# Expert down projection of a mixture-of-experts decoder step in two blocks of 512 columns in place of four of 256

### What does this kernel compute?

```python
def _swiglu(h, wg, wu, wd):
    return (jax.nn.silu(h @ wg) * (h @ wu)) @ wd

def _moe(h, rw, rb, wg, wu, wd):
    logits = (h @ rw + rb).astype(F32)
    top_v, top_i = lax.top_k(logits, TOP_K)
    probs = jax.nn.softmax(top_v, axis=-1)
    comb = jnp.sum(jax.nn.one_hot(top_i, N_EXPERTS, dtype=F32) * probs[..., None], axis=-2)
    out = jnp.zeros_like(h)
    for e in range(N_EXPERTS):
        out = out + comb[..., e:e + 1] * _swiglu(h, wg[e], wu[e], wd[e])   # wg, wu: 1024 x 1408; wd: 1408 x 1024
    return out
```

### What was edited?

A down block is now 512 columns, a full PSUM bank. Its two chunks divide it by inner tiles: the first holds tiles 0 to 5 of the left 256 columns and 0 to 4 of the right, the second 6 to 10 and 5 to 10. Each such chunk arrives by two DMAs. Tile 5 is done in two products of 256 columns, the others in one of 512. Results are drained by halves, and orders around them move: `scatter(2)` behind the next expert's first projection on TensorE, `low(it + 1, 2)` ahead of `scattered(4)` and `scattered(5)` on VectorE.

```diff
-SMALLS_ODD = [..., "T3", "Sc0", "Sc1", "G1", "Sc2", ...]
+SMALLS_ODD = [..., "T3", "G1", "Sc0", "Sc1", "Sc2", ...]
...
+                    h, second = (c - N_UP) // 2, (c - N_UP) % 2
+                    dst, cut = mraw[c % MRAW], (5 if second else 6) * QTR
...
+                    sync.dma_start(dst[:, 0:cut], left).then_inc(mlanded[c % MRAW], 16)
+                    sync.dma_start(dst[:, cut:], right).then_inc(mlanded[c % MRAW], 16)
...
-                        if c > 8:
-                            result_high(c - 9)
+                        if c == 10:
+                            result_high(0)
...
-                    result_high(3)
+                    result_high(1)
...
-                        if c > 8:
-                            result_low(c - 9)
-                        if c > 9:
-                            scattered(2 * (c - 10))
-                            scattered(2 * (c - 10) + 1)
+                        if c == 10:
+                            result_low(0)
+                        if c == 11:
+                            for m in range(4):
+                                scattered(m)
...
-                    result_low(3)
+                    result_low(1)
+                    if not last:
+                        low(it + 1, 2)
                     scattered(4)
                     scattered(5)
-                    if not last:
-                        low(it + 1, 2)
                     scattered(6)
                     scattered(7)
...
-                pe.wait_ge(v_free, up_done(it, b - 2) if b >= 2 else down_done(it - 1, c))
+                pe.wait_ge(v_free, up_done(it, b - 2) if b >= 2 else down_done(it - 1, 3 if c else 1))
...
+                        for k in ks:
...
+                            if k == 5:
+                                o, w_h, w_l = slice(QTR * second, QTR * second + QTR), w_h[:, 5], w_l[:, 5]
+                            else:
+                                o, j = slice(0, 2 * QTR), k - 6 * second
+                                w_h, w_l = w_h[:, j:j + 7:6], w_l[:, j:j + 7:6]
+                            end = k == 5 + 5 * second
+                            pe.matmul(out[:, o], ht_hi[:, k], w_h, start=k == 0, stop=False)
+                            pe.matmul(out[:, o], ht_hi[:, k], w_l, start=False, stop=False)
+                            mm = pe.matmul(out[:, o], ht_lo[:, k], w_h, start=False, stop=end and bool(second))
...
-                    down(0, 0, last_tiles)
+                    down(8, range(0, 6))
                     transposed(3)
-                    down(1, 0, 4)
+                    down(9, range(5, last_tiles))
                     pe.wait_ge(small_free, small_no(r, p, e, "T3")[0] + 1)
-                    down(0, last_tiles, FT)
-                    down(1, 4, FT)
-                    scatter(0)
+                    down(9, range(last_tiles, FT))
                     if e and not last:
                         gather(*small_no(r, p, e, "G1"), 1)
-                    down(2, 0, FT)
+                    down(10, range(0, 6))
+                    scatter(0)
                     scatter(1)
...
-                    down(3, 0, FT)
-                    scatter(2)
+                    down(11, range(5, FT))
                     if not last:
...
                         projected(it + 1, 1 - e, 0)
+                    scatter(2)
                     scatter(3)
```

More of the change, by code:

```diff
@@ L72 @@
 assert MCHUNK == FT * QTR
-N_CHUNK = 12
+N_CHUNK, N_UP = 12, 8
 MRAW, MSPLIT = 4, 3
 BLK_TILES = [[k for k in range(FT) if b * BLK < P * (k + 1) <= (b + 1) * BLK] for b in range(4)]
-SMALLS_ODD = ["PS", "S", "T0", "T1", "T2", "G0", "T3", "Sc0", "Sc1", "G1", "Sc2", "Sc3", "G2", "G3", "Sc4", "Sc5", "Sc6", "Sc7"]
+SMALLS_ODD = ["PS", "S", "T0", "T1", "T2", "G0", "T3", "G1", "Sc0", "Sc1", "Sc2", "Sc3", "G2", "G3", "Sc4", "Sc5", "Sc6", "Sc7"]
 SMALLS_EVEN = [k for k in SMALLS_ODD if k[0] != "G"]
@@ L666, in item @@
                         sync.wait_ge(v_full, V.of[("wo", 1, KD - 1)][1] + 1)
-                    src = w_moe[c, u] if isinstance(u, int) else w_moe[c, bass.ds(u, 1)].rearrange("u p n -> p (u n)")
-                    sync.dma_start(mraw[c % MRAW][:, :], src).then_inc(mlanded[c % MRAW], 16)
+                    source = lambda c: w_moe[c, u] if isinstance(u, int) else w_moe[c, bass.ds(u, 1)].rearrange("u p n -> p (u n)")
+                    if c < N_UP:
+                        sync.dma_start(mraw[c % MRAW][:, :], source(c)).then_inc(mlanded[c % MRAW], 16)
+                        continue
+                    h, second = (c - N_UP) // 2, (c - N_UP) % 2
+                    dst, cut = mraw[c % MRAW], (5 if second else 6) * QTR
+                    left, right = (source(N_UP + 2 * h + q) for q in range(2))
+                    left, right = (left[:, 6 * QTR:], right[:, 5 * QTR:]) if second else (left[:, 0:6 * QTR], right[:, 0:5 * QTR])
+                    sync.dma_start(dst[:, 0:cut], left).then_inc(mlanded[c % MRAW], 16)
+                    sync.dma_start(dst[:, cut:], right).then_inc(mlanded[c % MRAW], 16)
             rounds(sync, lambda r: items(sync, r, item), ahead=lambda: sync.wait_ge(norm_summed, 2))
@@ L870, in high @@
             def high(it, c):
-                slot, loads = c % MRAW, 16 * (c // MRAW + 1) + 16 * (N_CHUNK // MRAW) * it
+                slot, loads = c % MRAW, 16 * (1, 2, 4)[c // MRAW] + 64 * it
                 act.wait_ge(mlanded[slot], loads)
@@ L1157, in square, with result_high @@
                         act.activation(sq_fin[:, k], x[:, k], ACT.Square).then_inc(sq_ready, 1)
-                    def result_high(q):
-                        if q == 0:
+                    def result_high(h):
+                        if h == 0:
                             act.wait_ge(small_free, small_no(r, p, e, "PS")[0] + 1)
-                        act.wait_ge(v_full, wide(it, 8 + q))
-                        act.activation(ym_hi[:, QTR * q:QTR * q + QTR], wide_bank[q][:, 0:QTR], ACT.Copy,
+                        act.wait_ge(v_full, wide(it, N_UP + 1 + 2 * h))
+                        act.activation(ym_hi[:, 2 * QTR * h:2 * QTR * h + 2 * QTR], wide_bank[h][:, :], ACT.Copy,
                                        scale=slot_w[:, 0:1]).then_inc(ym_hi_ready, 1)
@@ L1172, in item @@
                             hidden_high((c - 3) // 2)
-                        if c == 11 and e and not last:
-                            tokens_high(*small_no(r, p, e, "G1"), 1)
-                        if c > 8:
-                            result_high(c - 9)
+                        if c == 10:
+                            result_high(0)
+                            if e and not last:
+                                tokens_high(*small_no(r, p, e, "G1"), 1)
                         if c == 10 and last and isinstance(r, int):
@@ L1900, in hidden_low, with result_low @@
                             .then_inc(small_free, 1)
[L1902 to L1906, removed]
+                    def result_low(h):
+                        dve.wait_ge(ym_hi_ready, h + 1 + 2 * it)
+                        c = slice(2 * QTR * h, 2 * QTR * h + 2 * QTR)
+                        dve.scalar_tensor_tensor(ym_lo[:, c], wide_bank[h][:, :], slot_w[:, 0:1],
+                                                 ym_hi[:, c].bitcast(F32), ALU.mult, ALU.subtract).then_inc(v_free, 2)
                     def summed(k):
@@ L2323, in transposed, with down @@
                         mm.then_inc(small_full, 1)
[L2325 to L2333, removed]
+                    def down(c, ks):
+                        h, second = (c - N_UP) // 2, (c - N_UP) % 2
+                        if ks[0] == 5 * second:
+                            pe.wait_ge(lo_ready, parted(it, c))
+                            pe.wait_ge(v_free, up_done(it, 2))
+                        out = wide_bank[h]
+                        for k in ks:
+                            w_h, w_l = (w[c % MSPLIT][:, :].rearrange("p (j n) -> p j n", n=QTR) for w in (mw_hi, mw_lo))
+                            if k == 5:
[7 more added lines that the diff above has]
+                            mm = pe.matmul(out[:, o], ht_lo[:, k], w_h, start=False, stop=end and bool(second))
+                            if end:
+                                mm.then_inc(v_full, 1)
                     def scatter(q):
```

### What does the profiler show before the change?

How to read it: one execution, slowest core, us unless ns; L and a number is a source line. 1 busy time by engine, 2 the same in 40 slices (tenths; PEclk the granted TensorE clock), 3 DMA queues, 4 the chain that set the end, 5 groups by cost and what they waited for, 6 DMA issues and landing times.

```text
span 1364.8 us, 22526 instructions
## 1 busy us (share of the span) xinstructions
PE 1271.0 (93%) x8926; PEld 1235.0 (90%) x8926; DVE 962.5 (71%) x1208; ACT 684.9 (50%) x788; POOL 94.7 (7%) x163
## 2 busy tenths in 40 slices
PE   4979799999899999879979999989999999999995
PEld 3968799899899999879869989989999999999995
DVE  7998824557677677455693346658988888888886
ACT  4556223345343344246722334467667667666763
POOL 5202102000200000010210200000000000000000
PEclk8988899999999999989989999979999999999998
DMA  6334735345565456174474535448887987987981
GB/s 229 113 109 91 158 140 154 105 154 180 195 202 168 155 182 227 44 253 145 108 144 142 150 97 165 169 165 323 318 330 288 331 324 287 335 339 265 336 330 44
DMA packets 49419, 272.74 MB, mean 200 GB/s; under 512 B 6209, under 2 KB 6785, under 8 KB 36273
## 3 DMA queue, kind: packets, MB, share of 16 engines
q1 hardware_dynamic: 42048, 243.55, 50.4%
q0 software_dynamic: 6704, 25.33, 7.9%
q10 hardware_dynamic: 576, 2.62, 0.5%
HBM read 260.87 MB, written 10.60 MB: 199 GB/s over the span
## 4 chain that ended last, share of the span: by engine, by line
PE 67%; DVE 19%; issue 7%; ACT 5%; DMA 1%; DVEq 0%; ACTq 0%; POOLq 0%
PE bank L2025 20%; PE bank L2027 19%; PE bank L2026 19%; DVE w_lo L1229 3%; DVE mw_lo L1235 2%; ACT mw_hi L875 2%; PE bank L2284 1%; PE bank L2016 1%; ACT w_hi L868 1%; DVE x L1919 1%; DMA mraw<-w_moe_in 1%; PE bank L2153 1%; PE s_bank L2153 1%; DVE acc L1613 0%; DMA small<-small_in 0%
## 5 line engine op out<-in xcount | busy, mean ns | idle before, releaser
L1235 DVE TENSOR_TENSOR mw_lo<-mraw,mw_hi 128x2816 fp32r<-128x2816 f32 x96 | 295.9, 3088 | 41.8 <-ACT mw_hi L875 41.5
L875 ACT ACTIVATE mw_hi<-mraw 128x2816 fp32r<-128x2816 f32 x96 | 245.2, 2555 | 17.9 <-PE bank L2027 16.8
L2025 PE MATMUL bank<-hn_hi,w_hi 128*128 128x320 f32 x656 | 214.4, 327 | 32.4 <-DVE w_lo L1229 19.5
L2026 PE MATMUL bank<-hn_lo,w_hi 128*128 128x320 f32 x656 | 206.6, 315 | 0.0
L2027 PE MATMUL bank<-hn_hi,w_lo 128*128 128x320 f32 x656 | 206.5, 315 | 0.0
L1229 DVE TENSOR_TENSOR w_lo<-raw,w_hi 128x1024 fp32r<-128x1024 f32 x128 | 154.8, 1225 | 72.6 <-ACT w_hi L868 70.9
L2025 PE MATMUL bank<-mw_hi,x_hi 128*128 128x352 f32 x512 | 168.2, 329 | 4.6 <-DVE x_lo L1860 3.1
L2027 PE MATMUL bank<-mw_hi,x_lo 128*128 128x352 f32 x512 | 165.5, 323 | 0.0
L2026 PE MATMUL bank<-mw_lo,x_hi 128*128 128x352 f32 x512 | 164.8, 322 | 0.0
L2025 PEld LDWEIGHTS bank<-hn_hi,w_hi 128*128 128x128 f32 x656 | 126.8, 193 | 39.1 <-DVE w_lo L1229 22.2
L868 ACT ACTIVATE w_hi<-raw 128x1024 fp32r<-128x1024 f32 x128 | 132.7, 1051 | 55.0 <-PE bank L2027 48.0
(11 more groups left out here) (466 smaller groups left out, 2796.4 us busy)
## 6 DMA issues: line engine op xcount, KB each, us to landing
mraw<-w_moe_in SPq DMA_DIRECT2D x96, 1408.0 KB, 7.6
raw<-w_in_in SPq DMA_DIRECT2D x88, 512.0 KB, 4.2
uraw<-w_gu_in SPq DMA_DIRECT2D x44, 512.0 KB, 3.7
raw<-w_br_in SPq DMA_DIRECT2D x24, 512.0 KB, 3.8
uraw<-w_dn_in SPq DMA_DIRECT2D x16, 704.0 KB, 4.2
raw<-w_wo_in SPq DMA_DIRECT2D x16, 512.0 KB, 3.8
toep<-k_scratch POOLq DMA_DIRECT2D x16, 256.0 KB, 10.9
pl<-pl_in POOLq DMA_DIRECT2D x2, 1840.0 KB, 8.3
```

The costliest lines, as they stand in the source:

```text
L875: act.activation(mw_hi[c % MSPLIT][:, :], mraw[slot][:, :], ACT.Copy).then_inc(hi_ready, 1)
L1235: dve.tensor_tensor(mw_lo[c % MSPLIT][:, :], mraw[c % MRAW][:, :], mw_hi[c % MSPLIT][:, :].bitcast(F32), ALU.subtract).then_inc(lo_ready, 1)
L2025: pe.matmul(out, w_h[k], x_h[k], start=start and k == 0, stop=False)
L2026: pe.matmul(out, w_h[k], x_l[k], start=False, stop=False)
```

### What were the times without the change?

| | |
|---|---|
| time, median of 3 runs (lowest to highest) | 1367.64 us (1365.8 to 1367.86) |
| profiled execution: its own time; its span | 1366.96 us; 1364.8 us |
| TensorE (PE) busy over the span | 1271.0 us, 93% |
| VectorE (DVE) busy; ScalarE (ACT) busy | 962.5 us, 71%; 684.9 us, 50% |
| `mw_lo` chunk on VectorE, mean, count | 3088 ns, 96 |
| `mw_hi` chunk on ScalarE, mean, count | 2555 ns, 96 |
| 1160 to 1220 us: PE, DVE, ACT busy of 60 us | 59.61, 53.76, 41.42 us |
| 1160 to 1220 us: granted TensorE clock; DMA share; GB/s | 1.00; 0.89; 332 |

### What was predicted before the run?

The prediction took TensorE to set the pace in the expert stage, busy 59.61 of 60 us. Its terms, -6 + 18 + 3 - 4, gave +11 us, so 1379 us, range 1368 to 1387.

### What happened to the run time?

The kernel now needs 2.8% more time.

The changed kernel takes 1405.36 us (median of four runs, 1404.30 to 1406.99) against 1367.75 us: a ratio of 1.0276, 95% interval 1.0263 to 1.0289, or 37.6 us more. Its profiled execution took 1405.9 us, with a span of 1403.7 us. VectorE and ScalarE are busy as long as before (961.5 and 684.8 us); TensorE is busy longer, 1287.1 us, though it has 480 matmuls fewer (8446 for 8926).

What follows compares the result with a forecast made beforehand.

Steps and rivals of the forecast that it cites:

- 6 us saved by fewer matmuls: TensorE, expert stage: 60 fewer matmuls per expert, each with about 0.013 us that does not scale, save 6 us over eight experts.
- 18 us of stops at PS: TensorE at seven changes of expert: waits about 2.3 us, nearer 2.9, for Sc5's release; 16 to 20 us, summed as 18.
- 3 us for results that come later: Expert stage: low parts of chunks 10 and 11 ahead of the first half's drain cost 2 us, the tail about 1 us.
- 4 us of old stops replaced: TensorE: some of the new wait takes the place of small stops it has now, perhaps 4 us.
- a stop of TensorE was priced at its length: TensorE, expert stage: what it gains or waits counts in full; the new stops entered the sum as 18 us.
- the forecast's way to the other side: At PS: its bank is released in time, only the saved matmuls remain, about 1362 us; faster by over 0.2% given 0.11.

### Why the prediction named the right stop and was too small in its sum

The forecast was +11 us, 1379 us, from four terms: 6 us saved by fewer matmuls, 18 us of stops at PS, 3 us for results that come later, and 4 us of old stops replaced. Measured were +37.6 us, 1405.4 us. (PS is TensorE's first small product of the next expert; Sc4 and Sc5 are two banks of scattered results that VectorE adds to `x`, and PS may start only when Sc5 is free.)

The main cause of the 37.6 us is the swap in VectorE's order, which puts a low part ahead of the adds of Sc4 and Sc5, and half of what it costs is TensorE's clock, which falls behind the stops: with the swap undone the changed kernel took 1378.1 us instead of 1405.4, and with nothing but the swap the kernel before took 1399.8 instead of 1368.1, about 16 of these 31.7 us by the clock.

- That PS waits for the adds of Sc4 and Sc5, which now stand behind a 3.08 us low part, at seven changes of expert: right. The stops were forecast at 16 to 20 us and measured 19.6. The shortest was forecast at 2.3 us and measured 2.33; four took 2.45 or 2.46. Two were longer than forecast, 3.75 us: there ScalarE loads an activation table (1.28 us) between the drain and the high part, which delays the low part. Without that the seven would come to some 17 us, still inside the forecast. ScalarE after, at one of them:

```profile
1031.17 0.69 ACT L1171 ACTIVATE ym_hi<-bank,slot_w 128x512 fp32r<-128x512 f32 x1 [3.40 <-PE bank L2349]
1031.87 1.28 ACT L883 ACT_TABLE_LOAD   x1
1033.17 5.00 ACT L883 ACTIVATE mw_hi<-mraw 128x2816 fp32r<-128x2816 f32 x2
```

- The step that failed: a stop of TensorE was priced at its length. The sum had no term for the lower clock behind it, which is about 20 us by the mean granted clock (0.95 over 400 us, 1.00 before). With the stops filled by matmuls that nothing uses, the changed kernel took 1394.2 us, 11.1 us less, although matmuls now stood where it had idled (16.6 us of them for 16.8 us of idle time). The kernel before already showed the pattern, at the start of the expert stage:

```profile
890.00:900.00 10.00, 7.94 (x46) 7.66 (x46) 8.14 (x31) 7.49 (x12) 0.00 (x0) 0.71 0.45 168
900.00:910.00 10.00, 9.27 (x44) 9.11 (x44) 3.87 (x5) 6.73 (x9) 0.00 (x0) 0.50 0.31 127
910.00:920.00 10.00, 8.34 (x58) 8.17 (x57) 5.00 (x6) 6.13 (x6) 0.00 (x0) 0.94 0.40 145
```

  (windows of 10 us: TensorE idles about 2 us in the first, and the clock is at 0.50 in the second). These rows could have put the term into the sum, though not its size.

- That results which come later cost 2 us in places and 1 us in the tail: too small. The tail's stop is 1.7 us for 0.6 before, as forecast. But the third gather of the next experts waits for the bank of Sc0, 1.7 us at three changes of expert, 5.2 us, and the first down matmuls wait 2.4 us for VectorE. With the swap undone 10.1 us stayed. Its stops (14.6 us against 4.1), its clock (about 4 us) and the matmuls saved (6 us) add up to 8.5 us, where the two profiled spans differ by 12.9, so some of it is not accounted for. Moving the adds of Sc0 and Sc1 forward as well did not help (1381.3 us): the stop reappeared at the next wait for VectorE. That VectorE's load in the shorter down stretch is what remains is read from these traces and was not isolated by a run; nor were the two DMAs per down chunk and the later place of `scatter(2)`, though no stop of TensorE listed here was put down to a DMA.

- That the new wait replaces small stops, some 4 us: right. The small stops of before came to 4.1 us, and in the changed kernel none of the four is left from 945 to 1345 us. With nothing but the swap 1.4 us of the 4.1 stayed, and with the swap undone in the changed kernel 3.2 us of stops at the projections came back.

- That 60 matmuls fewer per expert save 6 us: the distances agree, 0.23 us at 512 columns for 2 x 0.12. The gain was not isolated, and no kernel here came out below the kernel before.

With the measured sizes the four terms come to some 19 us (-6 + 19.6 + 9.3 - 4.1, the 6 not measured); the clock behind the stops is the rest of the 37.6.

That the order of adds and low part binds nothing, the forecast's way to the other side, did not happen: the stops at PS name the add as their releaser.

### What carries over to other kernels?

Before moving a long operation on an engine that is not the bottleneck, ask which buffer the short ones behind it free, and who takes that buffer next: here two adds of 1 us together, put behind a 3 us operation, cost 32 us in seven places. Price a stop of TensorE at its length plus the work lost at the lower clock behind it, which here doubled the price, and look in the old trace for a stop that already shows this. When a stop vanishes by reordering, look for the next wait on the same engine before counting it as won.

### What did the runs show of the hardware?

- TensorE's clock fell behind short stops. In the changed kernel each of the four stops of 2.45 or 2.46 us was followed by windows at or near 0.50, for some 6 us behind one and some 3 us behind the other three. With the stops filled by matmuls it still fell in both places where 1.4 us stayed idle behind them, and stayed at 1.00 at the five filled to the end. Not every stop did it: of three stops of 1.74 us at the gather one, at 1143 to 1145 us, was followed by windows at 1.00, and so were two of three stops of 2.01 us in the kernel with both pairs of adds moved forward.
- A matmul of 512 columns whose moving operand lies in two runs of 256 columns in a chunk starts 0.23 us after its predecessor, less than twice the 0.12 us of one of 256; no price of the two runs shows.
